# Dilated attention split into near keys by blocks and far keys by residue, with short dense heads ahead of it

## What was changed

The rows within each block of 128 are laid out by residue modulo 16 (by the host, with the order undone on the output). Dilated keys are split. Near: the own and the other core's blocks at block distances 0 to 4, in six units per 512 queries, some of which hold two or three key blocks side by side. Far: keys of the same residue, copied on GpSimd into a layout by residue (`KF3`), 16 x 128 queries against two halves of 128 keys, in short matmuls. The far result is copied to SBUF (`Ofar3`) and added when the near result leaves PSUM. Tables of weights are loaded in small pieces and spread by GpSimd. The order of tiles becomes: dense heads of the first 1,024 queries, dilated pairs (far, then near), the other dense heads. Two dense heads are loaded in the last chunk of the projections, where the first dilated pair was; w_o and w_ff1 are loaded during the last eight dense heads. Dilated tiles use two PSUM pairs for scores and two in turn for outputs.

```diff
-LU = 2304
-NTT = 2176
+LN = 768
+LU = LN + 392
...
-SP3 = (0, 1, 3)
+SPA = (0, 1)
+SPB = (0, 1, 3)
...
-            if 1 <= s <= 4 and k % 2 and k < 21:
-                table(10 * (s - 1) + k // 2)
+            if 1 <= s <= 4 and k % 2 and k < 13:
+                table(6 * (s - 1) + k // 2)
...
+def units_near(M):
     out = []
-    for i in range(max(0, 4 * M - 8), 4 * M + 4):
-        for other in (0, 1):
...
+    for slot, parts in ((3, ((0, 0, 0, 4),)), (2, ((1, 0, 1, 4), (-2, 0, 0, 1))),
+                        (1, ((2, 0, 2, 4), (-1, 0, 0, 2))), (7, ((0, 1, 0, 2), (2, 1, 2, 4))),
+                        (8, ((1, 1, 1, 3), (3, 1, 3, 4), (-1, 1, 0, 1))), (0, ((3, 0, 3, 4),))):
+        parts = [(block(4 * M + i, other), i0, i1) for i, other, i0, i1 in parts if 4 * M + i >= 0]
+        out.append((min(v[1] for v in parts), slot, parts))
+FAR = ((0, 16), (1, 80))
...
+before = {("b", 0, 0): [("la", 0)], ("b", 4, 0): [("la", 1)], ("f", 0, 0): [("lb", 8)], ("n", 0, 0): [("lb", 9)],
+          ("f", 1, 0): [("la", 2)], ("f", 2, 0): [("la", 3)]}
+for _k in range(3):
+    before[("b", 5 + _k, 0)] = [("tp", 0, _k)]
+    for _p in range(3):
+        before[("n", _p, 1 + _k)] = [("tp", _p + 1, _k)]
...
-    tiles_a = [("a", p, M, p, units_a(M)) for p in range(4) for M in range(4)]
-    tiles_b = [("b", 4 + 8 * M + h, M, h, units_b(M)) for M in range(2) for h in range(8)]
-    plan_a = order_attention(O, tiles_a + tiles_b, 3)
+    tiles = [("b", h, 0, h, units_b(0)) for h in range(8)]
+    for p in range(4):
+        tiles += [("f", p, rt, p, FAR) for rt in range(4)]
+        tiles += [("n", p, M, p, units_near(M)) for M in range(4)]
+    tiles += [("b", 8 + h, 1, h, units_b(1)) for h in range(8)]
+    plan_a = order_attention(O, tiles, 3)
+    NOSB = 4
...
+                    elif kind == "f":
+                        half, c0 = unit
+                        for j in range(4):
+                            for hd in range(2):
+                                rows = slice(hd * 64, hd * 64 + 64)
+                                res = slice((4 * M + j) * 8, (4 * M + j) * 8 + 8)
+                                mm = e.matmul(pairs[p][:, hd * 512 + j * 128 + c0:hd * 512 + (j + 1) * 128],
+                                              lhsT=KF3[rows, 4 * M + j, half * 128:(half + 1) * 128],
+                                              rhs=r3(P["Q"], 128)[rows, c0 // 8:16, res], start=True, stop=True)
...
+                    elif kind == "f":
+                        for j in range(4):
+                            for half, c0 in FAR:
+                                for hd in range(2):
+                                    mm = e.matmul(ot[0:65, hd * 512 + j * 128 + c0:hd * 512 + (j + 1) * 128],
+                                                  lhsT=PA[load % 2]["VF"][:, half, 4 * M + j, hd * 65:(hd + 1) * 65],
+                                                  rhs=pb3[(g - 1 + half) % 6][:, hd, j * 128 + c0:(j + 1) * 128],
+                                                  start=half == 0, stop=half == 1)
+                        mm.then_inc(pv_done, 2)
...
+                elif k == "of":
+                    e.tensor_copy(out=dst, in_=src).then_inc(oc_done, 1)
...
+                        for hd in range(2):
+                            cols = slice(hd * 512 + i0 * 128, hd * 512 + 512)
+                            far = Ofar3[:, hd, :].rearrange("p (r i a) -> p i r a", r=16, a=8)[:, 4 * M + i0:4 * M + 4]
+                            add = e.tensor_tensor(out=osb[d % NOSB][:, cols].rearrange("p (i r a) -> p i r a", r=16, a=8),
+                                                  in0=pairs[p][0:65, cols].rearrange("p (i r a) -> p i r a", r=16, a=8),
+                                                  in1=far, op=ALU.add)
...
+        def gp_tables(q, e, pair, part):
+            if part < 2:
+                if pair:
+                    q.wait_ge(s_full, far_end[pair - 1] + 1)
+                for b0 in (16 * part, 16 * part + 8):
+                    e.tensor_copy(out=r3(KF3.rearrange("p r c -> p (r c)"), 8).rearrange("p (r b) a -> p b r a", b=32)[:, b0:b0 + 8],
+                                  in_=P["K"].rearrange("p (b r a) -> p b r a", r=16, a=8)[:, b0:b0 + 8])
...
+            else:
+                e.memset(P["TT3"][:, :, 768:896], 0.0)
+                for hd in range(2):
+                    near = P["nr3"][:, hd, :].rearrange("p (d a r) -> p d r a", a=8, r=16)
+                    for slot, d0, n in ((0, 0, 3), (3, 0, 3), (7, 1, 2), (9, 1, 2), (11, 1, 1)):
+                        tt = e.tensor_copy(out=P["TT3"][:, hd, slot * 128:(slot + n) * 128].rearrange("p (d r a) -> p d r a", r=16, a=8),
+                                           in_=near[:, d0:d0 + 2 * n - 1:2])
...
+        def load_pair(q, e, pair):
+            e.dma_start(out=P["K"], in_=ka_d[pair]).then_inc(dk, 16)
+            for hd in range(2):
+                e.dma_start(out=P["nr3"][:, hd, :], ...).then_inc(dk, 16)
+                for c in range(8):
+                    e.dma_start(out=P["fr3"][n0:n0 + 32, hd, 256 * half:256 * half + w], ...).then_inc(dk, 16)
+            e.dma_start(out=P["Q"], in_=qa_d[pair]).then_inc(d, 16)
+            e.dma_start(out=P["V"], in_=va_d[pair]).then_inc(d, 16)
+            for half in range(2):
+                for a in range(16):
+                    e.dma_start(out=P["VF"][8 * a:8 * a + 8, half, :, :],
+                                in_=va_d[pair, :, 16 * half + a, :].rearrange("(r n) d -> n r d", n=8)).then_inc(d, 16)
...
-                    load_tile(q, e, 0)
+                    load_head(q, e, 0)
+                    load_head(q, e, 1)
...
+                if k == "la":
+                    pair = t[1]
+                    if pair >= 2:
+                        q.wait_ge(pv_done, pair_end[pair - 2] + 1)
+                    load_pair(q, e, pair)
```

More of the change, by code:

```diff
@@ L220, in table @@
         b, u = O.ring("P", PB)
-        O.add("tt", m // 5, m % 5, b, u)
+        O.add("tt", m // 3, m % 3, b, u)
     def slots(s):
@@ L256, in order_proj @@
             if s == 7 and k == 14:
-                O.add("pre", O.so_far("stg"))
+                O.add("pre")
             for m, side_fn in enumerate(side):
@@ L260, in order_proj, with block @@
                     side_fn()
-            if 1 <= s <= 4 and k % 2 and k < 21:
-                table(10 * (s - 1) + k // 2)
+            if 1 <= s <= 4 and k % 2 and k < 13:
+                table(6 * (s - 1) + k // 2)
     return O.cut()
-def units_a(M):
+def block(i, other):
+    return 8 * (i // 4) + 4 * other + i % 4
+def units_near(M):
     out = []
-    for i in range(max(0, 4 * M - 8), 4 * M + 4):
-        for other in (0, 1):
[L271 to L276, removed]
+    for slot, parts in ((3, ((0, 0, 0, 4),)), (2, ((1, 0, 1, 4), (-2, 0, 0, 1))),
[3 more added lines that the diff above has]
+        out.append((min(v[1] for v in parts), slot, parts))
+    return out
+FAR = ((0, 16), (1, 80))
 def units_b(M):
@@ L283, in units_b @@
         for other in (0, 1):
-            out.append((8 * (i // 4) + 4 * other + i % 4, max(0, i - 8 * M), not other and i >= 8 * M))
+            out.append((block(i, other), max(0, i - 8 * M), not other and i >= 8 * M))
     return out
@@ L294, in order_attention @@
             groups.append((kind, load, M, h, f, unit, k == 0, k == len(units) - 1))
-    g0 = O.so_far("g")
+    last_use = {}
+    free_for = {}
+    out_of = {}
+    turns = {"b": 0, "n": 0, "f": 0}
     def score(k):
         kind, load, M, h, f, unit, first, last = groups[k]
-        g = O.nth("g")
         if first:
[L301 to L304, removed]
+            for what in before.get((kind, load, M), ()):
+                O.add(*what)
+        banks = SPB if kind == "b" else SPA
+        p = banks[turns[kind] % len(banks)]
+        turns[kind] += 1
+        ready = last_use.get(p)
+        last_use[p] = ("e", k + 1)
+        out_of[k] = p
+        O.add("S", kind, k, load, M, h, unit, first, p, ready)
     def value(k):
         kind, load, M, h, f, unit, first, last = groups[k]
-        O.add("PV", kind, g0 + k, load, M, h, f, unit, first, last, O.so_far("mb"))
-        if last:
-            O.add("oc", kind, f, g0 + k)
-            O.later(10, lambda: O.add("rc", f))
-            O.later(18, lambda: O.add("fm", kind, f, M, h))
+        if first:
+            p = 2 if kind == "b" else 3 - f % 2
+            free_for[f] = (p, last_use.get(p))
+            last_use[p] = ("o", f + 1)
+        p, ready = free_for[f]
+        if kind != "f" or last:
+            O.add("PV", kind, k, load, M, h, f, unit, first, last, p, ready)
+        if last:
+            if kind == "f":
+                O.add("of", f, k, p, M)
+            else:
+                d = O.nth("d")
+                O.add("oc", kind, f, k, p, M, d)
+                O.later(10 if kind == "b" else 5, lambda: O.add("rc", d))
+                O.later(18 if kind == "b" else 14, lambda: O.add("fm", kind, d, M, h))
     score(0)
```

(113 more changed lines are left out.)

213 lines of the change are left out of this document (118 added, 95 removed).

## What the kernel has to compute

```python
DILATED_BRANCHES = ((128, 1), (512, 4), (2048, 16))
for window, dil in DILATED_BRANCHES:
    offs = dil * arange(window // dil + 1)
    logits = einsum('bqhd,bqkhd->bhqk', qi, k[:, tq - offs]) * scale + rel_bias[bucket(offs)]
    # softmax of each branch, then branch outputs weighted by their denominators
...
mixed = concat(dilated heads A (8 of 64), dense causal latent heads B (8, keys of 96))
h = x + mixed @ w_o
h = h + relu(rms_norm(h) @ w_ff1)**2 @ w_ff2
```

## Where the time went without the edit

| | us |
|---|---|
| median of 3 runs (lowest, highest) | 1580.31 (1579.87, 1671.23) |
| profiled execution, its time / its span | 1590.95 / 1589.0 |
| TensorE busy | 1378.1 (87%) |
| ScalarE busy | 849.0 (53%) |
| VectorE busy | 628.1 (40%) |
| GpSimd busy | 254.2 (16%) |
| exponentials of dilated heads (L897), 280 | 206.8 busy |
| score matmuls of dilated heads (L705), 560 | 104.7 busy |
| value matmuls of dilated heads (L724), 560 | 160.2 busy |
| weights' multiplication (L1090), 280 | 168.9 busy |

### One profiled run, no edit

How to read it: one execution, slowest core, us unless ns; L and a number is a source line. 1 busy time by engine, 2 the same in 40 slices (tenths; PEclk the granted TensorE clock), 3 DMA queues, 4 the chain that set the end, 5 groups by cost and what they waited for, 6 DMA issues and landing times.

```text
span 1589.0 us, 23713 instructions; the slowest of 8 cores (1553.3 to 1589.0 us)
## 1 busy us (share of the span) xinstructions
PE 1378.1 (87%) x6943; PEld 610.4 (38%) x7032; DVE 628.1 (40%) x1062; ACT 849.0 (53%) x1517; POOL 254.2 (16%) x276
## 2 busy tenths in 40 slices
PE   0988978879849888898879999968899999999999
PEld 0444444444412222223333333324444444444444
DVE  5545555555527685774221101114541240231321
ACT  2565566566538786788879999933330130220210
POOL 3151241421501121121212001112200000000000
PEclk9999999999968897889989999979999999999999
DMA  9925525332281303102665555329841101102001
GB/s 178 193 80 136 134 75 140 102 108 55 59 209 39 116 15 115 30 22 68 131 136 115 99 117 99 79 68 252 267 82 45 62 1 54 53 1 80 27 19 61
DMA packets 89787, 147.86 MB, mean 93 GB/s; under 512 B 20256, under 2 KB 62496, under 8 KB 88128
## 3 DMA queue, kind: packets, MB, share of 16 engines
q1 hardware_dynamic: 64416, 120.21, 26.3%
q0 software_dynamic: 25248, 26.13, 11.1%
HBM read 128.28 MB, written 44.04 MB: 108 GB/s over the span
## 4 chain that ended last, share of the span: by engine, by line
PE 68%; DMA 9%; ACT 9%; issue 6%; DVE 6%; SPq 1%; ACTq 0%; POOL 0%; DVEq 0%; POOLq 0%; another core or an unknown queue 0%
PE pp L766 14%; PE pp L776 14%; PE pp L712 8%; PE pp L735 7%; PE pp L724 6%; PE pp L605 4%; DMA h_d<-arena 3%; PE pp L705 3%; PE pp L591 3%; ACT arena L897 3%; PE pp L613 2%; DMA arena<-arena 2%; PE pp L677 1%; ACT arena L902 1%; DVE arena L1103 1%
## 5 line engine op out<-in xcount | busy, mean ns | idle before, releaser
L902 ACT ACTIVATE arena<-pp,arena 128x1024 bf16<-128x1024 f32 (+7 forms) x384 | 295.6, 916 | 25.9 <-PE pp L712 25.5
L926 ACT ACTIVATE arena<-pp 128x512 f32<-128x512 f32 x128 | 76.7, 599 | 315.8 <-PE pp L766 314.1
L897 ACT ACTIVATE arena<-pp 128x1024 bf16<-128x1024 f32 (+3 forms) x280 | 206.8, 826 | 70.8 <-PE pp L705 67.3
L766 PE MATMUL pp<-arena 128*128 128x512 bf16 x1003 | 223.0, 382 | 1.1
L776 PE MATMUL pp<-arena 128*128 128x512 bf16 x1004 | 220.6, 379 | 1.1
L712 PE MATMUL pp<-arena 96*128 96x512 bf16 (+3 forms) x640 | 188.8, 363 | 18.7 <-ACT arena L902 13.4
L735 PE MATMUL pp<-arena 128*65 128x512 bf16 (+3 forms) x640 | 190.2, 365 | 14.7 <-DVE arena L1103 14.3
L1090 DVE TENSOR_TENSOR arena<-arena 128x1024 bf16<-128x1024 bf16 (+3 forms) x280 | 168.9, 633 | 84.4 <-ACT arena L897 81.8
L724 PE MATMUL pp<-arena 128*65 128x512 bf16 (+3 forms) x560 | 160.2, 372 | 29.3 <-DVE arena L1090 18.3
L1231 POOL TENSOR_TENSOR arena<-arena 64x512 bf16<-64x512 f32 x64 | 86.0, 1343 | 537.5 <-DMA arena<-rd_d 532.9
L766 PEld LDWEIGHTS pp<-arena 128*128 128x128 bf16 x1024 | 100.8, 98 | 122.4 <-issue 3.3
(11 more groups left out here) (130 smaller groups left out, 1332.9 us busy)
## 6 DMA issues: line engine op xcount, KB each, us to landing
arena<-xr SPq DMA_DIRECT2D x48, 512.0 KB, 6.2
arena<-w_ff POOLq DMA_DIRECT2D x16, 1024.0 KB, 11.5
arena<-rd_d SPq DMA_DIRECT2D x32, 256.0 KB, 3.6
h_d<-arena SPq DMA_DIRECT2D x16, 512.0 KB, 9.0
arena<-h_d SPq DMA_DIRECT2D x16, 512.0 KB, 3.4
out<-arena SPq DMA_DIRECT2D x16, 512.0 KB, 2.6
uscr<-arena SPq DMA_DIRECT2D x8, 576.0 KB, 3.8
arena<-uscr SPq DMA_DIRECT2D x8, 544.0 KB, 11.0
```

The costliest lines, as they stand in the source:

```text
L766: mm = e.matmul(ps[b], lhsT=W13[:, kk, f * 128:(f + 1) * 128], rhs=hnT4[:, c, kk, :], start=(kk == 0), stop=(kk == 7))
L897: e.activation(out=pb3[g % 6][:, :, cols], in_=r3(pairs[SP3[g % 3]], 512)[:, :, cols], func=AF.Exp, scale=SCALE_A).then_inc(e_done, 1)
L902: e.activation(out=pf[:, i0 * 128:1024], in_=pairs[SP3[g % 3]][:, i0 * 128:1024], func=AF.Exp, scale=rkB3[:, n, h:h + 1]).then_inc(e_done, 1)
```

## Measured

The kernel now needs 1.3% less time.

| | us |
|---|---|
| median before, of the runs beside it | 1584.11 |
| median after (lowest) | 1563.06 (1561.54) |
| ratio after / before, 95% interval | 0.9868 [0.9835, 0.9902] |
| profiled execution, its time / its span | 1564.39 / 1562.8 |
| TensorE, ScalarE, VectorE, GpSimd busy | 1262.2, 736.8, 556.5, 342.0 |

The kernel is 1.3% faster, about 21 us, where 138 were forecast: a small gain, inside the band of 2% that the forecast gave a chance of 0.03. The work did leave: TensorE is busy 116 us less and ScalarE 112 us less. The time did not follow.

A forecast was written before the change was run, and what follows sets the result against it. It took the dilated heads as bound nearly equally by ScalarE and TensorE, VectorE near. From 1580 us it subtracted 128 there, 9 before attention and 4 for table slots: 1439, stated as 1442, range 1412 to 1485.

The forecast's parts named there:

- Less work makes the dilated heads 155 us long: Dilated heads: fewer exponential and matmul columns were to bring the stage from 283 to 155 us, bubbles included.
- the 512 short far matmuls: TensorE in the dilated heads: matmuls of 112 or 48 columns, estimated at 0.07 us each, 36 us.
- the evictions: VectorE in the dilated heads: 16 far and 16 near, estimated at 1.1 and 1.5 us, 42 us together.
- GpSimd's table copies: GpSimd in the dilated heads: an estimated 60 us added to finishing multiplies that stay at 45 us.
- They took 283 us before: Dilated heads before the change: 283 us for 280 score units, 1.01 us each.
- All of it lies on the path, with some bubbles: Dilated heads: all 128 us saved shorten the kernel, as a barrier precedes the stage and dense heads follow.
- the unlikely other side: Dilated pairs: 53 transfers hold the queue 26 us and delay denominators; 1590 us. Chances: within 2% 0.03, slower 0.02.
- slow matmuls: Dilated heads, part of the case against the gain: small matmuls run at 0.2 us.
- If all the 128 us go, the time is 1590 us: Whole kernel: if queue, GpSimd copies and small matmuls cancel the dilated heads' saving of 128 us, it takes 1590 us.
- Dense heads stay as they are: Dense heads, like the feed-forward part, were to keep their time.
- The still time between projection and attention shrinks from 17 us to 8: Between projection and attention: a smaller first load cuts the engines' standstill from 17 to about 8 us.
- The fewer table slots: Table loading: sixteen fewer slots were to give 4 us.

## Review

### Why the gain was forecast at 138 us and came out at 21

The main cause of the outcome: the changed kernel loads a pair of dilated heads by 53 transfers, which SyncE's queue issues in one block of 31 to 34 us, and the loads of dense heads and the round trips of the softmax denominators wait behind it. (The kernel before used 5 transfers and 3.7 us.) Five gaps on TensorE sum to 107 us (15 and 27 in the first dense heads, 31, 28 and 6 in the dilated); some 6 us of each of the last three stay when no pair is loaded, which leaves about 89 us to the queue. For the two gaps in the first dense heads this is read from the trace, as no run left out the loads behind which they stand. With the same 53 transfers handed out between units the kernel took 1510.9 us in place of 1563.1 (0.953 of the kernel before); with the loads of the last two pairs left out it took 1510.8, and the dilated heads 157 us in place of 209. The time followed the gaps: 48 us less of them in that run and 52 us less time; 34 us less of them and 34 us less time with 23 transfers a pair in place of 53.

Point by point:

- *Less work makes the dilated heads 155 us long.* Right for the arithmetic: with two of the four loads away they took 157 us. The sums for each engine held too: ScalarE 96 forecast and 102 measured, VectorE 112 and 123, TensorE 127 and 116, GpSimd 105 and 121. Some terms in them were estimated without a row. Of these, the 512 short far matmuls took about 29 us where 36 were assumed, the evictions 38 for 42, GpSimd's table copies 73 for 60. VectorE's multiplications, forecast at 70, took 88.
- *They took 283 us before.* Mis-sized by 18: cut at the last copy from PSUM it is 265. The window had 18 us of dense heads in it. The gain to be had was 110 us, not 128.
- *All of it lies on the path, with some bubbles.* This is the step that failed. The forecast priced each engine's work and left SyncE's queue out of the sum, though it had counted it: 53 transfers at 0.49 us, 26 us a pair. It was put aside as the unlikely other side, in company with slow matmuls. It was no tail: it happened for all four pairs, at 0.6 us a transfer. It cost about 52 us in the dilated heads (209 against 157 without two of the loads) and, by the two gaps of 15 and 27 us, most of the 44 us by which the first dense heads grew (147 against 103); handing out the transfers gave back 24 of the 44.
- *If all the 128 us go, the time is 1590 us.* The forecast's own terms give 1567 for that case, since it kept 13 us elsewhere. That the measured 1563 is near it is chance: the dilated heads did become 56 us shorter, and the first dense heads 44 us longer, which no side of the forecast had.
- *Dense heads stay as they are.* Wrong for the first eight. The loads of pairs 0 and 1 were placed in them, and a dense head of 13 us, of which two are loaded ahead, can't bridge a queue that is shut for 31 to 34 us. The last eight, with no pair to load, took 212 us against 216.
- *The still time between projection and attention shrinks from 17 us to 8.* It hardly did: TensorE's idle time before the first scores went from 18.7 to 16.7 us. The fewer table slots gave about the 4 us forecast, since that idle time began 3.6 us earlier.

The account closes: the gain that the sum forecast and that of the profiled executions, 141 and 26 us, differ by 115. That is 54 in the dilated heads (209 against 155) and 44 in the first dense heads, 18 for the wrong window, 7 for the start, less 8 that the last dense heads and the feed-forward part gave.

Why a late denominator stops everything: VectorE runs in program order and has the reciprocal in front of the next pair's multiplications. In the kernel after it waited 32.7 us for one denominator, with TensorE's value matmuls behind it. What it waited for was the denominator itself, not a free buffer: the value had been copied from PSUM 33 us before its transfer was issued.

The number of transfers set this, far more than their bytes. With 2 transfers in place of 32 for the far values (same bytes, same rows) the block was 20 us and the gap 20 (1529.3 us); with 32 transfers of a sixteenth of the rows for two pairs it was 28 us and the gaps 26 and 29 (1554.7 us). In "DMA: Bandwidth & Descriptors", under "Issuing engines are not separate DMA queues", the Trainium skill says that what a second issuing engine saves is the sequencer's time to initiate, "usually small relative to the DMA itself". No run here loaded from a second queue. The page speaks of one DMA, and what it says does not carry over to a block of 53 small ones: there the initiating alone held the queue 31 us, and the same bytes in 23 transfers held it 20.

GpSimd was a plausible rival. Its ten table copies took 6.4 us while VectorE was mostly idle and 16.3 us beside it, and VectorE's multiplications of 128x1024 averaged 0.92 us in place of 0.71 before the change. The Trainium skill's page "SBUF — State Buffer", section "SBUF: two separate sides", tells of a port pair that the two engines lock against each other for a whole instruction; the trace agrees with it in that both grew. For the time it mattered little: with the transfers handed out, leaving the copies out for two pairs gave 1507.0 us against 1510.9, within the intervals.

With both remedies (23 transfers, handed out) the kernel took 1496.1 us, and pairs 1 and 2 still 47 us each against 35 and 38 for the others, the first dense heads 117 against 103 before. The trace of that run puts most of this down to the same wait. In pairs 1 and 2 VectorE waited 17 and 16 us for denominators, against 1 and 2 us in the others, and TensorE stood idle 14 and 12 us behind VectorE and behind late tables. Of this, 6 and 4 us are the wait at the start of a pair, which stays when no pair is loaded; the other 8 us each are about what these pairs took beyond their 38 and 39 us without loads. In the first dense heads TensorE's value matmuls waited 13 us for VectorE's multiplications, against 0.3 us in the kernel before. What stays open is the part of the lower granted clock there (0.81 in the dense heads, against 0.88 before): no run separates it, and loading from a second engine's queue was not tried.

### What to carry to other kernels

Write a line for the issuing queue in the sum, as for any engine: transfers times issue time, and what stands behind them in program order. A block that outlasts the work loaded ahead of it shows as idle time: here blocks of 31 to 34 us gave gaps of 15 to 31 us. When small transfers replace a large one, hand them out between latency-bound ones from the start; here that alone gave 52 us. Keeping short round trips off the queue that does the bulk loads is the next thing to try, and no run here shows what it gives. Cut windows at the instruction that ends a stage, not at round numbers.

### What the runs showed of the hardware that was not expected

- Issuing a transfer held SyncE's queue, on average, 0.47 us with 8 rows, 0.54 to 0.63 us with 128 rows, and 3.3 us with 2,048 rows of 260 bytes: a fixed part, and a part that shows only for many rows.
- The granted clock of TensorE fell in a long gap, which adds to the gap's price. In the dilated heads it averaged 0.86 before, 0.73 with the block of transfers, and 0.82 with the loads of two pairs left out. Long gaps are not all of it: with the transfers handed out no gap over 7.1 us was left, and the mean was still 0.74. What held it down there was not isolated. In the kernel after it fell to 0.5, the lower of its two levels (1.2 GHz), in the gap from 648 to 672 us, in which TensorE was busy 0.8 us, and in the 18 us after it the mean was still 0.66:

```profile
648.00:672.00 24.00, 0.78 (x8) 0.16 (x4) 0.00 (x0) 1.45 (x2) 0.00 (x0) 0.50 0.52 120
672.00:690.00 18.00, 9.14 (x69) 4.42 (x70) 11.09 (x18) 6.87 (x9) 10.69 (x7) 0.66 0.14 33
```
